# A hybrid attention and FFN layer: own tokens' squares summed ahead of one product, the norm weight folded into K's split, the first output tile stored first

## The chip, the cores and the metric

The kernel runs on the 8 cores of one Trainium2 chip. Each core takes 256 of the 2048 tokens and works without the others. The metric is the device time in microseconds of the slowest core. The engines are named TensorE (PE in the rows, PEld for its weight loads), VectorE (DVE), ScalarE (ACT), GpSimd (POOL) and SyncE (SP).

## The reference

One layer over x of 2048 x 1024 in fp32:

```python
h = rms_norm(x, norm1_w); z = h @ w_in
# z is split into q, k, v, r, low (gated linear attention) and sq, sk, sv (window attention)
x = x + concat(gla_mixer(...), swa_sink_mixer(...)) @ w_out
x = x + conv_ffn(rms_norm(x, norm2_w), w_up, conv_w, conv_b, w_down)
return rms_norm(x, final_norm_w)
def rms_norm(x, w):
    var = mean(x * x, axis=-1)
    return x * rsqrt(var + 1e-6) * w
```

What matters here are the mean of the squares of x over its 1024 features, the multiplication by `norm1_w` ahead of the K projection, and the last `rms_norm`, whose two halves of 128 tokens are the output tiles.

## The kernel before

**Work and data.** A product with fp32 accuracy is made of three products of parts: each operand x is split into `hi` (rounded by ScalarE) and `lo = x - hi` (VectorE), and the helper `three` (lines 527 to 531) issues hi x hi, hi x lo and lo x hi. Every weight chunk of 128 x 1024 of the list `CHUNKS` (`sk`, `sv`, `sq0` and so on, 96 in all) is loaded by SyncE in one stream (line 442), split by ScalarE (line 902) and VectorE (line 1197) and used by TensorE. The items `w_0`, `w_1`, ... in the orders are these splits, by number.

**The state of all earlier tokens.** Instead of handing a state from core to core, each core computes it from all earlier tokens, in 14 tiles of 128 rows. A tile i has the items `cols_i` (split of the transposed tile), `Ka_i` and `Kb_i` (projection by `wkl`, the K columns and the low-rank gate's, lines 545 to 556), `lowT_i`, `pre_i`, `cum_i` (decay) and `KXa_i` to `KXd_i`. Between these items lie the steps for the core's own 256 tokens with their 128 tokens of window: projections (`sk` to `r3`, line 602), rope, scores, spans.

**The order is written out by hand.** `ORDER` (lines 121 to 162) has one list for each engine, and each engine works through its own list strictly in order, waiting on semaphores inside of the items. TensorE's list begins `Ka_0 Kb_0 rstd sk sv lowT_0 sq0 pre_0 sq1 rope_sk Ka_1`; ScalarE's begins `wkl0 wkl1 cols_0 wkl2 wkl3 h0 square0 square1 w2 w_0 h1 w_1 rows_0 w_2 rstd Kb_0 sk w_3`; VectorE's is in the diff. A step alternates between two PSUM banks, and the next user of a bank waits until it is free.

**The mean square of the own tokens.** x of the core lies transposed, 8 chunks of features by 384 tokens. `square0` and `square1` (ScalarE, line 976) square four chunks each, once their halves `x_own` have landed. TensorE's item `rstd` (lines 589 to 594) multiplies each of the eight squared chunks by a matrix of ones into one bank, so that each partition holds the sum over all features; each of these plain fp32 products is two instructions in the trace. VectorE's item `rstd` (line 1264) makes `msq` of it, ScalarE's item `rstd` takes ln and exp, VectorE's `newton` sharpens it, and from `sv` on the products are scaled by it (line 1276). ScalarE's `h0`, `h1` (line 985) and VectorE's `h_lo0`, `h_lo1` (line 1306) split x times `norm1`, which `sk` and the others multiply by.

**K's weights.** `wkl` is loaded in four parts of two chunks (line 425). For each part VectorE multiplies it by `norm1` in place (items `wkln`, line 1500), ScalarE rounds it (`wkl`, line 1100), and VectorE subtracts (`wkl`, line 1506); TensorE's first tile waits for each pair (line 552).

**The first loads.** GpSimd issues its list `loads` (line 122), with `own0` and `own1` for the two halves of x. SyncE issues the four parts of `wkl`, waits for the first row tile (line 428), and then issues the stream.

**The end.** The last sums stand in `kx_ps`, two banks of 512 columns for each of the two output tiles. ScalarE squares each with a sum (line 1167). VectorE's `y_norm(b)` (line 1638) multiplies bank b by the final norm weight into `fin[0]` or `fin[1]`, `add_eps(t)` (line 1642) adds the two half sums, GpSimd takes the power -0.5 (line 523, semaphore `fin_rstd`). ScalarE scales `fin[0][:, 0:512]` (line 1172) and `fin[1][:, 0:384]` (line 1174) and stores the latter itself; VectorE scales the rest, the second tile's first (lines 1655 and 1657); SyncE stores the second tile's rest and then the whole first tile (lines 444 and 446).

Of the kernel before, what the change touches and what calls it, by code (L numbers as in the profile page):

```python
# [88 lines left out]
for name, width in (("norm1", KD), ("norm2", KD), ("onorm", 1), ("cb", 2 * NF), ("cw", 3 * 2 * NF), ("sinks", SH)):  # L89
# [13 lines left out]
    square0 square1 newton h0 h1 h_lo0 h_lo1 rope sine gate_w lowb q_first diff levels0 levels1 levels2 levels3 mult times0 times1 times2 times3  # L103
# [8 lines left out]
def stage(item):  # L112
# [38 lines left out]
        wkln0 wkl0 wkln1 wkln2 wkl1 wkln3 wkl2 wkl3 cols_0 h_lo0 rope w_0 h_lo1 w_1 rstd tables w_2 Kb_0 newton sv  # L151
        w_3 sine gate_w cols_1 rope_sk pre_0 w_4 glo_0 low rope_sq0 cum_0 Kb_1 rows_0 cols_2 w_5 rope_sq1 rope_sq2
        pre_1 w_6 glo_1 w_7 rows_1 cum_1 rows_2 Kb_2 k0 cols_3 score1_0 pre_2 glo_2 rope_sq3 Kb_3 cum_2 rows_3
        cols_4 pre_3 glo_3 k1 cum_3 w_8 q_first w_9 Kb_4 score1_1 rows_4 score0 cols_5 pre_4 glo_4 lowb q0 w_10
        rows_5 Kb_5 q1 cum_4 cols_6 w_11 pre_5 w_12 glo_5 gk norm0 cum_5 w_13 Kb_6 w_14 cols_7 pre_6 rows_6 w_15
        glo_6 w_16 r0 norm1 cum_6 Kb_7 cols_8 rows_7 r1 pre_7 w_17 glo_7 Kb_8 rows_8 cum_7 cols_9 r3 r2 pre_8
        levels0 glo_8 mult cum_8 levels1 Kb_9 times0 cols_10 pre_9 levels2 glo_9 rows_9 cum_9 span0 times1 Kb_10
        cols_11 score2_0 pre_10 rows_10 glo_10 w_18 times2 cum_10 Kb_11 cols_12 rows_11 span1 levels3 pre_11 glo_11
        score2_1 span2 Kb_12 cum_11 span3 norm2 span4 cols_13 times3 pre_12 glo_12 span5 rows_12 span6 Kb_13 cum_12
        rows_13 pre_13 w_19 glo_13 w_20 w_21 cum_13 span7 span8 sums w_22 w_23 w_24  # L160
# [4 lines left out]
def program(nc, t_in, out):  # L165
    sems = {}

    def sem(name):
        if name not in sems:
            sems[name] = nc.alloc_semaphore(name=name)  # L170
        return sems[name]
# [249 lines left out]
    with nc.Block() as block:  # L421
        @block.sync
        def _(sp):
# [102 lines left out]
        def _(pe):  # L526
# [15 lines left out]
            def prefix(name, i):  # L542
                u = i % 2
                bank = (a_ps, r_ps)[u]
                if name in ("Ka", "Kb"):
# [1239 lines left out]
```

## Time and profile before

| | us |
|---|---|
| median of 3 runs | 477.12 |
| lowest and highest of them | 465.1 and 500.4 |
| the profiled execution, its own time | 464.73 |
| its span, from the first to the last instruction, slowest core (core 3) | 462.9 |
| the spans of the 8 cores | 456.4 to 462.9 |

The profile is one execution. All times in its rows are microseconds from the start of the core's span. TensorE's busy times are modelled at the ends of products, so two products that follow one another overlap in the rows; the difference between two starts is what a product takes.

### The profile page before, as it was taken

Reading aid. Unit: us, or ns where it says so; the run is one execution under the profiler, and the core shown is the slowest. Engines: PE = TensorE matmul, PEld = TensorE weight load, DVE = VectorE, ACT = ScalarE, POOL = GpSimd, SP = SyncE. Lnnn points to the kernel's source line nnn. Section 1 sums busy time; section 2 is a strip of 40 time slices with the busy share of each in tenths; the row PEclk is TensorE's granted clock in tenths of the full one; section 3 lists DMA queues with packets and bytes.
Section 4 is the critical chain, followed back from the end, with each engine's and each line's share of the span. In section 5 each row is a group of like instructions: output and inputs, shape, how many; then the busy total and the mean of one; then the engine's idle time right before and its main releaser. Section 6 shows DMA issues by size and latency. Waiting matters only on the chain.

```text
span 462.9 us, 8201 instructions; the slowest of 8 cores (456.4 to 462.9 us)
## 1 busy us (share of the span) xinstructions
PE 427.1 (92%) x3146; PEld 396.1 (86%) x3146; DVE 350.1 (76%) x635; ACT 281.1 (61%) x500; POOL 55.3 (12%) x95
## 2 busy tenths in 40 slices
PE   0669999999999999898999999999999999999993
PEld 0559999889999896796988999999999999999992
DVE  3758795778685899878666878888788788788764
ACT  2658655657875777678654666655556556556533
POOL 6010123220222223210001300000000000000000
PEclk9979999999999999979999999999999999999998
DMA  8975143353355422210563835565555555556102
GB/s 217 252 268 168 62 181 137 137 182 118 118 177 181 138 92 92 93 45 2 183 270 104 308 121 185 183 188 183 185 183 184 183 182 184 183 182 193 36 0 91
DMA packets 19846, 71.44 MB, mean 154 GB/s; under 512 B 2259, under 2 KB 2403, under 8 KB 19808
## 3 DMA queue, kind: packets, MB, share of 16 engines
q1 hardware_dynamic: 14688, 52.30, 33.9%
q0 software_dynamic: 4976, 18.42, 12.4%
q8 instruction: 25, 0.41, 0.4%
q10 hardware_dynamic: 144, 0.20, 0.1%
q14 instruction: 13, 0.11, 0.1%
HBM read 69.86 MB, written 1.05 MB: 153 GB/s over the span
## 4 chain that ended last, share of the span: by engine, by line
PE 74%; DVE 7%; DMA 7%; ACT 6%; issue 3%; POOL 2%; DVEq 0%; ACTq 0%; POOLq 0%
PE own_ps L529 8%; PE own_ps L530 8%; PE own_ps L531 8%; PE kx_ps L529 7%; PE kx_ps L531 7%; PE kx_ps L530 7%; DMA x_rows_raw<-in_x_rows 5%; PE r_ps L529 4%; PE a_ps L529 4%; PE r_ps L531 4%; PE r_ps L530 4%; PE a_ps L531 4%; PE a_ps L530 4%; DMA w_raw<-in_stream 2%; PE own_ps L676 1%
## 5 line engine op out<-in xcount | busy, mean ns | idle before, releaser
L1197 DVE TENSOR_TENSOR w_split<-w_raw,w_split 128x1024 fp32r<-128x1024 f32 x96 | 116.8, 1218 | 9.4 <-ACT w_split L902 9.3
L902 ACT ACTIVATE w_split<-w_raw 128x1024 fp32r<-128x1024 f32 x96 | 100.3, 1047 | 6.2 <-DMA w_raw<-in_stream 6.1
L529 PE MATMUL own_ps<-h_hi,w_split 128*128 128x258 f32 (+1 forms) x320 | 92.9, 290 | 4.7 <-DVE w_split L1197 4.2
L530 PE MATMUL own_ps<-h_lo,w_split 128*128 128x258 f32 (+1 forms) x320 | 92.3, 288 | 0.0
L531 PE MATMUL own_ps<-h_hi,w_split 128*128 128x258 f32 (+1 forms) x320 | 92.2, 288 | 0.0
L529 PEld LDWEIGHTS own_ps<-h_hi,w_split 128*128 128x128 f32 x320 | 61.3, 192 | 6.3 <-DVE w_split L1197 4.8
L530 PEld LDWEIGHTS own_ps<-h_lo,w_split 128*128 128x128 f32 x320 | 61.3, 191 | 0.4
L531 PEld LDWEIGHTS own_ps<-h_hi,w_split 128*128 128x128 f32 x320 | 61.1, 191 | 0.0
L529 PE MATMUL kx_ps<-kd_hi,x_rows_hi 128*128 128x256 f32 x112 | 34.1, 305 | 2.4 <-DVE kd_lo L1257 2.1
L1142 ACT ACTIVATE conv_gate<-gate_scaled,params 128x256 f32<-128x256 f32 x22 | 13.2, 602 | 37.4 <-DVE gate_scaled L1590 37.4
L529 PE MATMUL kx_ps<-w_split,gated_hi 128*128 128x512 f32 x88 | 34.7, 395 | 0.5 <-DVE gated_lo L1623 0.5
L530 PE MATMUL kx_ps<-w_split,gated_hi 128*128 128x512 f32 x88 | 34.8, 395 | 0.0
L531 PE MATMUL kx_ps<-w_split,gated_lo 128*128 128x512 f32 x88 | 34.8, 395 | 0.0
L531 PE MATMUL kx_ps<-kd_hi,x_rows_lo 128*128 128x256 f32 x112 | 32.1, 286 | 0.0
L530 PE MATMUL kx_ps<-kd_lo,x_rows_hi 128*128 128x256 f32 x112 | 32.0, 286 | 0.0
L529 PE MATMUL a_ps<-wkl_hi,x_cols_hi 128*128 128x272 f32 x56 | 17.5, 313 | 15.4 <-DVE x_cols_lo L1213 15.4
L1146 ACT ACTIVATE conv_up<-up_scaled,params 128x256 f32<-128x256 f32 x22 | 13.3, 602 | 28.8 <-DVE up_scaled L1590 28.7
L529 PEld LDWEIGHTS kx_ps<-kd_hi,x_rows_hi 128*128 128x128 f32 x112 | 21.7, 194 | 4.8 <-DVE kd_lo L1257 2.9
L529 PE MATMUL a_ps<-h_hi,w_split 128*128 128x258 f32 x88 | 25.3, 288 | 0.0
L530 PE MATMUL a_ps<-h_lo,w_split 128*128 128x258 f32 x88 | 24.9, 284 | 0.0
L531 PE MATMUL r_ps<-h_hi,w_split 128*128 128x258 f32 x88 | 24.9, 283 | 0.0
L531 PE MATMUL a_ps<-h_hi,w_split 128*128 128x258 f32 x88 | 24.9, 283 | 0.0
(390 smaller groups left out, 1143.5 us busy)
## 6 DMA issues: line engine op xcount, KB each, us to landing
w_raw<-in_stream SPq DMA_DIRECT2D x96, 512.0 KB, 4.4
x_cols_raw<-in_x_cols POOLq DMA_DIRECT2D x14, 512.0 KB, 4.7
x_rows_raw<-in_x_rows POOLq DMA_DIRECT2D x14, 512.0 KB, 4.1
x_own<-in_x_own POOLq DMA_DIRECT2D x2, 768.0 KB, 13.9
wkl_raw<-in_wkl SPq DMA_DIRECT2D x4, 272.0 KB, 5.5
masks_in<-in_masks POOLq DMA_DIRECT2D x1, 512.0 KB, 18.0
final_norm<-in_final_norm_w POOLq DMA_DIRECT2D x1, 512.0 KB, 4.7
out_dram<-fin SPq DMA_DIRECT2D x1, 512.0 KB, 3.6
```

Source lines behind the costliest of these rows:

```text
L529: pe.matmul(dst, lhs[0], rhs[0], start=first, stop=False, skip_group_check=check)
L530: pe.matmul(dst, lhs[0], rhs[1], start=False, stop=False, skip_group_check=check)
L531: return pe.matmul(dst, lhs[1], rhs[0], start=False, stop=last, skip_group_check=check)
L676: last = pe.matmul(second(o, w), kq[r, l, c], second(kq[r, l, c], w), start=True, stop=True)
L902: act.activation(w_parts[slot(n)][0], w_raws[slot(n)][:], ACT.Copy).then_inc(sem("w_hi"), 1)
L1142: act.activation(cg[u][:], zg[u][:, 2:MIX], ACT.Identity, scale=cw[:, 2, c:c + 1], bias=cb[:, c:c + 1]).then_inc(sem("gate_tap"), 1)
L1146: act.activation(cu[u][:], zu[u][:, 2:MIX], ACT.Identity, scale=cw[:, 2, NF + c:NF + c + 1], bias=cb[:, NF + c:NF + c + 1]).then_inc(sem(" ...
L1197: dve.tensor_tensor(lo, w_raws[slot(n)][:], hi.bitcast(F32), ALU.subtract).then_inc(sem("w_lo"), 1)
```

## The change

Three edits:

1. *Sum of squares.* VectorE gets two items. `sqs0`, behind `rope`, adds squared chunks 2 and 3 to chunks 0 and 1. `sqs1`, behind `w_1`, adds chunks 6 and 7 to 4 and 5, then these two to the first two, then the second to the first, and signals `xo_sum`. TensorE's item `rstd` waits for it and multiplies this one chunk by the ones. TensorE's and ScalarE's lists are as before.
2. *K's weights.* The items `wkln` are gone. ScalarE rounds each chunk of 272 columns with the scale `norm1`, straight from what was loaded, and VectorE computes raw times `norm1` minus `hi` in one operation for each chunk. TensorE's first tile waits for each chunk.
3. *The end.* VectorE scales the first tile's second half right after `add_eps(1)`, ahead of the last `y_norm`; SyncE stores the whole first tile and then the second half of the second; the border of the second tile's two stores moves from 384 to 512.

```diff
@@ ORDER, "dve" (its first lines)
-        wkln0 wkl0 wkln1 wkln2 wkl1 wkln3 wkl2 wkl3 cols_0 h_lo0 rope w_0 h_lo1 w_1 rstd tables w_2 Kb_0 newton sv
-        w_3 sine gate_w cols_1 rope_sk pre_0 w_4 glo_0 low rope_sq0 cum_0 Kb_1 rows_0 cols_2 w_5 rope_sq1 rope_sq2
+        wkl0 wkl1 wkl2 wkl3 cols_0 h_lo0 rope sqs0 w_0 h_lo1 w_1 sqs1 rstd tables w_2 Kb_0 newton sv w_3 sine
+        gate_w cols_1 rope_sk pre_0 w_4 glo_0 low rope_sq0 cum_0 Kb_1 rows_0 cols_2 w_5 rope_sq1 rope_sq2 pre_1 w_6
...
@@ SyncE, the end
-            sp.wait_ge(sem("fin1"), 1)
-            sp.dma_start(out[P:2 * P, 384:], fin[1][:, 384:]).then_inc(sem("store"), 16)
             sp.wait_ge(sem("fin0"), 2)
             sp.dma_start(out[0:P, :], fin[0][:]).then_inc(sem("store"), 16)
+            sp.wait_ge(sem("fin1"), 1)
+            sp.dma_start(out[P:2 * P, 512:], fin[1][:, 512:]).then_inc(sem("store"), 16)
@@ TensorE
-                            pe.wait_ge(sem("wkl_lo"), k // 2 + 1)
+                            pe.wait_ge(sem("wkl_lo"), k + 1)
...
                     pe.wait_ge(sem("const_load"), 16)
-                    for k in range(KD):
-                        pe.wait_ge(sem("xo_sq"), 2 * k // KD + 1)
-                        last = pe.matmul(bank(item)[:, 0:KEYS], ones, own_sq[:, k, :], start=(k == 0), stop=(k == KD - 1))
+                    pe.wait_ge(sem("xo_sum"), 1)
+                    last = pe.matmul(bank(item)[:, 0:KEYS], ones, own_sq[:, 0], start=True, stop=True)
                     last.then_inc(done, 1)
@@ ScalarE
-                    act.wait_ge(sem("wkl_n"), q + 1)
-                    ks = slice(2 * q, 2 * q + 2)
-                    act.activation(wkl_hi[:, ks], wkl_raw[:, ks], ACT.Copy).then_inc(sem("wkl_hi"), 1)
+                    act.wait_ge(sem(f"wkl_load{q}"), 16)
+                    act.wait_ge(sem("param_load"), 16)
+                    for k in (2 * q, 2 * q + 1):
+                        act.activation(wkl_hi[:, k], wkl_raw[:, k], ACT.Copy, scale=norm1[:, k:k + 1]
+                                       ).then_inc(sem("wkl_hi"), 1)
...
-            act.activation(fin[1][:, 0:384], fin[1][:, 0:384], ACT.Copy, scale=frs[:, 1:2]
+            act.activation(fin[1][:, 0:512], fin[1][:, 0:512], ACT.Copy, scale=frs[:, 1:2]
                            ).then_inc(sem("fin_first"), 1)
             act.wait_ge(sem("fin_first"), 1)
-            act.dma_start(out[P:2 * P, 0:384], fin[1][:, 0:384]).then_inc(sem("store"), 16)
+            act.dma_start(out[P:2 * P, 0:512], fin[1][:, 0:512]).then_inc(sem("store"), 16)
@@ VectorE
+                elif item == "sqs0":
+                    dve.wait_ge(sem("xo_sq"), 1)
+                    did(dve.tensor_tensor(own_sq[:, 0:2], own_sq[:, 0:2], own_sq[:, 2:4], ALU.add))
+                elif item == "sqs1":
+                    dve.wait_ge(sem("xo_sq"), 2)
+                    did(dve.tensor_tensor(own_sq[:, 4:6], own_sq[:, 4:6], own_sq[:, 6:8], ALU.add))
+                    did(dve.tensor_tensor(own_sq[:, 0:2], own_sq[:, 0:2], own_sq[:, 4:6], ALU.add))
+                    dve.tensor_tensor(own_sq[:, 0], own_sq[:, 0], own_sq[:, 1], ALU.add).then_inc(sem("xo_sum"), 1)
...
-                if item.startswith("wkln"):
-                    q = int(item[4])
-                    ks = slice(2 * q, 2 * q + 2)
-                    dve.wait_ge(sem(f"wkl_load{q}"), 16)
-                    dve.tensor_tensor(wkl_raw[:, ks], wkl_raw[:, ks], norm1[:, ks].unsqueeze(2).to_broadcast([P, 2, KL]),
-                                      ALU.mult).then_inc(sem("wkl_n"), 1)
-                elif item.startswith("wkl"):
+                if item.startswith("wkl"):
                     q = int(item[3])
-                    ks = slice(2 * q, 2 * q + 2)
-                    dve.wait_ge(sem("wkl_hi"), q + 1)
-                    dve.tensor_tensor(wkl_lo[:, ks], wkl_raw[:, ks], wkl_hi[:, ks].bitcast(F32), ALU.subtract
-                                      ).then_inc(sem("wkl_lo"), 1)
+                    for k in (2 * q, 2 * q + 1):
+                        dve.wait_ge(sem("wkl_hi"), k + 1)
+                        dve.scalar_tensor_tensor(out=wkl_lo[:, k], in0=wkl_raw[:, k], scalar=norm1[:, k:k + 1],
+                                                 in1=wkl_hi[:, k].bitcast(F32), op0=ALU.mult, op1=ALU.subtract
+                                                 ).then_inc(sem("wkl_lo"), 1)
...
             add_eps(1)
+            dve.wait_ge(sem("fin_rstd"), 1)
+            dve.wait_ge(sem("y_norm"), 2)
+            dve.tensor_scalar(fin[0][:, 512:], fin[0][:, 512:], frs[:, 0:1], None, ALU.mult).then_inc(sem("fin0"), 1)
             y_norm(3)
             dve.wait_ge(sem("fin_rstd"), 2)
             dve.wait_ge(sem("y_norm"), 4)
-            dve.tensor_scalar(fin[1][:, 384:], fin[1][:, 384:], frs[:, 1:2], None, ALU.mult).then_inc(sem("fin1"), 1)
-            dve.wait_ge(sem("fin_rstd"), 1)
-            dve.tensor_scalar(fin[0][:, 512:], fin[0][:, 512:], frs[:, 0:1], None, ALU.mult).then_inc(sem("fin0"), 1)
+            dve.tensor_scalar(fin[1][:, 512:], fin[1][:, 512:], frs[:, 1:2], None, ALU.mult).then_inc(sem("fin1"), 1)
```

## Rows read from the trace of the kernel before

**Rows 1.** Busy time and share of each engine over the span, core 3.

```profile
PE 427.1 (92%) x3146; PEld 396.1 (86%) x3146; DVE 350.1 (76%) x635; ACT 281.1 (61%) x500; POOL 55.3 (12%) x95
```

**Rows 2.** Windows of core 3: length, busy of five engines, clock, DMA, GB/s.

```profile
30.00:35.00 5.00, 5.00 (x16) 5.00 (x17) 4.30 (x10) 4.63 (x8) 1.78 (x3) 0.50 0.32 131
...
41.00:240.00 199.00, 190.95 (x1541) 176.62 (x1539) 156.44 (x300) 136.61 (x279) 38.01 (x62) 0.98 0.36 127
```

**Rows 3.** Cores: first to last instruction, and mean granted clock.

```profile
core 0: 461.5 us, clock 0.988
...
core 3: 462.9 us, clock 0.981
```

**Rows 4.** The chain of waits, core 3, 0 to 60: start, length, what.

```profile
18.64 8.77 DMA w_raw<-in_stream
```

**Rows 5.** Timeline of TensorE, core 3: start, length, line, what [idle before].

```profile
15.41 0.60 PE L529 MATMUL a_ps<-wkl_hi,x_cols_hi 128*128 128x272 f32 x1 [15.41 <-DVE x_cols_lo L1213]
...
18.65 0.28 PE L531 MATMUL a_ps<-wkl_hi,x_cols_lo 128*128 128x272 f32 x1
...
19.91 5.74 PE L593 MATMUL own_ps<-x_own_square,consts 128*128 128x384 f32 x16
29.80 0.69 PE L529 MATMUL own_ps<-h_hi,w_split 128*128 128x384 f32 x1 [4.16 <-DVE w_split L1197]
...
35.85 0.34 PE L530 MATMUL own_ps<-h_lo,w_split 128*128 128x384 f32 x1
...
40.88 0.27 PE L559 MATMUL a_ps<-consts,low_aug 128*128 128x128 f32 x1
```

**Rows 6.** Timeline of core 0 at the same place, VectorE and TensorE.

```profile
35.17 0.55 DVE L1264 TENSOR_SCALAR mean_square<-own_ps 128x384 f32<-128x384 f32 x1
...
41.06 0.27 PE L559 MATMUL a_ps<-consts,low_aug 128*128 128x128 f32 x1
```

**Rows 7.** Timeline of VectorE, core 3, 0 to 50 us.

```profile
7.05 0.72 DVE L1500 TENSOR_TENSOR wkl_raw<-wkl_raw,params 128x544 f32<-128x544 f32 x1
...
28.52 1.23 DVE L1197 TENSOR_TENSOR w_split<-w_raw,w_split 128x1024 fp32r<-128x1024 f32 x1 [4.42 <-ACT w_split L902]
...
32.67 1.22 DVE L1197 TENSOR_TENSOR w_split<-w_raw,w_split 128x1024 fp32r<-128x1024 f32 x1
33.81 0.55 DVE L1264 TENSOR_SCALAR mean_square<-own_ps 128x384 f32<-128x384 f32 x1
...
41.16 0.56 DVE L1276 TENSOR_TENSOR z_sv<-own_ps,rstd_own 128x384 f32<-128x384 f32 x1 [1.01 <-PE own_ps L531]
```

**Rows 8.** Timeline of ScalarE, core 3, 0 to 50 us.

```profile
14.26 2.13 ACT L985 ACTIVATE h_hi<-x_own,params 128x384 fp32r<-128x384 f32 x4 [0.89 <-DMA x_own<-in_x_own]
...
21.27 1.49 ACT L976 ACTIVATE x_own_square<-x_own 128x1536 f32<-128x1536 f32 x1 [3.49 <-DMA x_own<-in_x_own]
```

**Rows 9.** TensorE's waits, 40 to 240: total us, times, longest.

```profile
PE kx_ps L529 <- DVE kd_lo L1257: 2.1, 3, 0.9
PE own_ps L676 <- DVE intra L1429: 1.8, 1, 1.8
```

**Rows 10.** Timeline of the end, core 3: ScalarE, VectorE, SyncE.

```profile
456.95 0.72 ACT L1172 ACTIVATE fin<-fin,final_rstd 128x512 f32<-128x512 f32 x1
...
457.08 0.68 DVE L1638 TENSOR_TENSOR fin<-kx_ps,final_norm 128x512 f32<-128x512 f32 x1
...
457.82 0.61 ACT L1174 ACTIVATE fin<-fin,final_rstd 128x384 f32<-128x384 f32 x1 [0.15 <-POOL final_rstd L523]
...
458.34 0.48 DVE L1657 TENSOR_SCALAR fin<-fin,final_rstd 128x512 f32<-128x512 f32 x1
...
458.85 0.43 SPq L446 DMA_DIRECT2D out_dram<-fin  x1
```

**Rows 11.** Stores: issue, KB each, us from issue to landing.

```profile
out_dram<-fin SPq DMA_DIRECT2D x1, 512.0 KB, 3.6
out_dram<-fin SPq DMA_DIRECT2D x1, 320.0 KB, 2.6
```

More of the change, by code:

```diff
@@ L102 @@
 NO_PRODUCTS = STATE + [w + n for w in ("exp", "norm") for n in "012"] + """
-    square0 square1 newton h0 h1 h_lo0 h_lo1 rope sine gate_w lowb q_first diff levels0 levels1 levels2 levels3 mult times0 times1 times2 times3
+    square0 square1 sqs0 sqs1 newton h0 h1 h_lo0 h_lo1 rope sine gate_w lowb q_first diff levels0 levels1 levels2 levels3 mult times0 times1 times2 times3
     """.split()
@@ L150 @@
     "dve": """
-        wkln0 wkl0 wkln1 wkln2 wkl1 wkln3 wkl2 wkl3 cols_0 h_lo0 rope w_0 h_lo1 w_1 rstd tables w_2 Kb_0 newton sv
-        w_3 sine gate_w cols_1 rope_sk pre_0 w_4 glo_0 low rope_sq0 cum_0 Kb_1 rows_0 cols_2 w_5 rope_sq1 rope_sq2
[L153 to L160, printed above, removed]
+        wkl0 wkl1 wkl2 wkl3 cols_0 h_lo0 rope sqs0 w_0 h_lo1 w_1 sqs1 rstd tables w_2 Kb_0 newton sv w_3 sine
+        gate_w cols_1 rope_sk pre_0 w_4 glo_0 low rope_sq0 cum_0 Kb_1 rows_0 cols_2 w_5 rope_sq1 rope_sq2 pre_1 w_6
+        glo_1 w_7 rows_1 cum_1 rows_2 Kb_2 k0 cols_3 score1_0 pre_2 glo_2 rope_sq3 Kb_3 cum_2 rows_3 cols_4 pre_3
+        glo_3 k1 cum_3 w_8 q_first w_9 Kb_4 score1_1 rows_4 score0 cols_5 pre_4 glo_4 lowb q0 w_10 rows_5 Kb_5 q1
+        cum_4 cols_6 w_11 pre_5 w_12 glo_5 gk norm0 cum_5 w_13 Kb_6 w_14 cols_7 pre_6 rows_6 w_15 glo_6 w_16 r0
+        norm1 cum_6 Kb_7 cols_8 rows_7 r1 pre_7 w_17 glo_7 Kb_8 rows_8 cum_7 cols_9 r3 r2 pre_8 levels0 glo_8 mult
+        cum_8 levels1 Kb_9 times0 cols_10 pre_9 levels2 glo_9 rows_9 cum_9 span0 times1 Kb_10 cols_11 score2_0
+        pre_10 rows_10 glo_10 w_18 times2 cum_10 Kb_11 cols_12 rows_11 span1 levels3 pre_11 glo_11 score2_1 span2
+        Kb_12 cum_11 span3 norm2 span4 cols_13 times3 pre_12 glo_12 span5 rows_12 span6 Kb_13 cum_12 rows_13 pre_13
+        w_19 glo_13 w_20 w_21 cum_13 span7 span8 sums w_22 w_23 w_24
     """.split(),
```

## The prediction

> **What bounds the kernel now.** I read the engines' shares first, then the cores, then the chain of waits of the slowest core, then each engine's timeline at the places that the change touches. TensorE is busy 427.1 of 462.9 us [rows 1], and from 41 to 240 us it stands idle for 199.00 - 190.95 = 8.05 us only [rows 2]: whatever delays TensorE ahead of 41 us is likely to be still there at the end. The cores don't wait for each other; the slowest, core 3, sets the time, with core 0 only 1.4 us behind it [rows 3]. Most of its 35.8 us without a product lie at the two ends. In front the chain is not TensorE's but the transfers': SyncE, which waits for the first row tile, issues the stream's first chunk at 18.64, it lands 8.77 later at 27.4, ScalarE and VectorE split it, and `sk` starts at 29.80 [rows 4]. Ahead of `sk` stand, in TensorE's fixed order, `Ka_0`, `Kb_0` and the sum of squares `rstd`; all three are done by 25.6 (29.80 less the idle 4.16 us ahead of it) [rows 5]. So the first question for each edit is not how much work it saves ahead of 29.80, but whether TensorE is still free at 29.80.
>
> **Part 1, the sum of squares.** The change removes 14 of the 16 instructions of line 593. In core 3 the 16 took 5.74 us, 0.36 each, from 19.91 on [rows 5]. They end 4.16 us before anything follows them, so taking them out gives nothing. What is added is on VectorE: `sqs0` behind `rope`, and `sqs1` behind `w_1`. `sqs0` is one addition of 768 elements a partition. An fp32 product of two tensors took 0.56 us at 384 elements (`z_sv`) and 1.22 at 1024 (`w_split`) [rows 7], which gives 0.56 + 384/640 x 0.66 = 0.95 us at 768. Behind `rope`, VectorE is free for 4.42 us, from 24.1 to 28.52 [rows 7]: `sqs0` costs nothing there (if that cover were gone, 0.95).
>
> `sqs1` is the step that decides. VectorE's order is `w_0 h_lo1 w_1 sqs1 rstd`. It waits neither for data nor for room, since the squares are ready at 22.8 [rows 8], but it stands in the queue behind `w_1`, and `w_1` ends with the start of the next instruction at 33.81 (where `mean_square` now starts) [rows 7]. From there: 0.95 + 0.95 + 0.56 for the three additions, each of which waits for the one before: 33.81 + 2.46 = 36.27, and with the signals between them I take 36.4. TensorE's order has not been changed: `rstd` stands ahead of `sk`. So `sk`, `sv` and all that follows now wait for an instruction that VectorE reaches only after two weight splits, and `sk`'s own operands, ready at 29.8, wait with it.
>
> The one product that is left is two instructions of 384 columns. Before, most of it at the high level, one took 0.36 [rows 5]. Here TensorE will have been idle for some 16 us. After 4.16 us of idle the granted clock of the next stretch was 0.50, that is 1.2 GHz, and the products of `sk` went one each 0.32; when it rose to 2.4 GHz, one each 0.173 (35.85 to 40.88 for 29 of them) [rows 2, 5]. I take twice 0.64 (2 x 0.36 as a lower bound, 0.7, and 2 x 0.64 = 1.3 by the ratio of the two steps as the upper), so `sk` starts at 37.7, against 29.80: 7.9 us later.
>
> Now the end of `sv`. 48 products at the high level are 48 x 0.173 = 8.3 us, plus 0.2 for the first. The low level lasted 3.2 us (15.41 to 18.65) and some 5.8 (29.80 to shortly before 35.85) from two starts [rows 5]. Of that 1.3 falls on the `rstd` product; in the 1.9 to 4.5 that are left, each us gives 46% less work: 0.9 to 2.1 us. `sv` ends at 37.7 + 0.2 + 8.3 + 0.9 to 2.1 = 47.1 to 48.3, against 40.88: 6.2 to 7.4 us later, and I take 6.8. Core 3 paid 2.6 us for the low level before, so it loses less than the 7.9. Core 0: `mean_square` at 35.17 [rows 6], so `sk` at 39.0, `sv` done at 49.0 against 41.06, 8.0 later, and 461.5 + 8.0 = 469.5, almost level with 462.9 + 6.8 = 469.7.
>
> What of it comes back? VectorE's next items (mean square, tables, `newton`) took from 33.81 to 40.15 (41.16 less 1.01), 6.3 us; started after the product at 37.8 they end at 44.1 and are covered by `sv`. But VectorE then waits for `sv` (line 1276), as it does now by 1.01 us [rows 7], and `w_3`, `sine`, `cols_1` are queued behind it; ScalarE waits for `lowT_0`, behind `sv` as well. All three engines are locked together at `sv`, then as now. The waits of TensorE behind 41 us are for VectorE's chain (2.1 for `kd_lo`, 1.8 ahead of a span product, and smaller ones) [rows 9], work that comes after `sv`; none is for a transfer. I take 0 of it back (at most the 8.05).
>
> **Part 2, the norm weight in K's split.** Removed: VectorE's four multiplications of 544 elements, 0.72 each [rows 7]. ScalarE's four splits of 544 become eight of 272 with a scale, VectorE's four become eight scalar-tensor-tensor of 272. ScalarE took 2.13 for four scaled copies of 384, 0.53 each (L985) [rows 8], VectorE 0.56 for one fp32 operation of two tensors of 384 [rows 7]; so at most 8 x 0.53 = 4.3 on ScalarE and 8 x 0.56 = 4.5 on VectorE, which had 8 x 0.72 = 5.8. K's first product, at 15.41 [rows 5], may move by those 1.3 us earlier, or by as much later if ScalarE's part is now the slower. All of it lies ahead of an idle time that reaches from about 20 to 36.4 now, so it costs nothing at either bound.
>
> **Part 3, the end.** VectorE now scales the first tile's right half after `add_eps(1)`: 457.08 + 0.48, then the last `y_norm` 0.68 to 458.2, then 0.48 for the second tile's half, ready near 458.8. ScalarE's first half is done at 457.67, so SyncE issues the 512 KB at 457.7 instead of 458.85. ScalarE's second piece grows from 384 to 512 columns, 0.61 to 0.72, and is ready to be issued near 458.6; SyncE's last 256 KB at 458.8 [rows 10]. The last store, 512 KB, took 3.6 us from 458.85 to 462.45; the one of 320 KB took 2.6 [rows 10, 11]. So the first tile lands at 457.7 + 3.6 = 461.3, and the last 256 KB, alone, at 458.8 + 2.6 = 461.4, 1.05 earlier than the end now. As they overlap with the first tile's, I take 0.8, with 0.3 (they land one behind the other) and 1.2 (the whole shift of the first issue) as bounds.
>
> By row, shrinking the last store from 512 to 320 KB shortened its landing by 1.0 us. The Trainium skill, "DMA: Bandwidth & Descriptors" (section "Anatomy of one DMA — SWDGE (gpsimd) path"), states of another queue's transfers that each carries a fixed part of about 2.0 us, mostly completion, whatever its size; by that rule the last store of 256 KB can't land before 460.8, and the end would come 1.6 earlier at most. The trace agrees so far: 320 KB took 2.6, and 512 KB not 1.6 times as long.
>
> **The sum.** 462.9 + 6.8 - 0.8 = 468.9 for the span; the profiled execution took 464.73, 1.8 more than its span, so 470.7 us, 6.0 us or 1.3% slower than 464.73. The median of the runs shown, 477.12, is 12.4 above that execution (465.1 is the lowest). A median that stands as far above its own profile would be 483; the range's high end takes that in.
>
> **The rivals.** (a) *Nothing is late:* the sums end before the first weights. Then the time is 464.73 - 0.8 = 463.9. For it: the squares are ready at 22.8, and VectorE is idle for 4.42 us ahead of 28.52. Against it: the written order; it would need `sqs1` ahead of `w_0`. 6%. (b) *Given back, not slower:* TensorE's delay is eaten by its own waits between 41 and 240 us, because VectorE arrives there with less backlog. It decides from 6.0 us given back (6.8 - 0.8) of the 8.05 that there are; with all of it the time is 464.7 + 6.8 - 8.05 - 0.8 = 462.7. For it: VectorE is free for 3 us before `sv` ends. Against it: those waits are for work behind `sv`. 5%. (c) *Slower by over 2%:* the clock stays at 1.2 GHz through `sk` and `sv`, after 16 us of idle. 48 x (0.32 - 0.173) = 7.1 us: `sv` ends at 53.3, 12.4 later, and the time is 464.7 + 12.4 - 0.8 = 476.3. It decides where the low level lasts over 11.7 us of `sk` and `sv` (5.4 / 0.46). For it: the longer idle; against: it lasted 3.2 and 5.8 us in the two stretches shown. 10%. (d) *The end gives nothing*, so that a part of the change doesn't do what it says: 471.5, inside the forecast.
>
> **How the numbers follow.** The forecast has 79%, its own range 468.5 to 473.5 (core 3's 6.2 to core 0's 8.6, the end's 0.3 to 1.2), with 6% of it in a tail beyond 474, where the slowest core meets its first chunk later. 2% or 9.3 us is about what a measurement of this kernel can tell from no change. Slower: (c) and the tail, 0.16. Faster: 0.02. Within 2%: 0.82. The range, 463.5 to 484, holds (a), the forecast and (c) and leaves out only (b)'s low end.
>
> **What would show it.** In the profile after: two instructions instead of 16 at the sum of squares, started near 36.4 behind three additions of 0.95, 0.95 and 0.56; TensorE idle from about 20 to 36; `sk` near 37.7 at steps of 0.32; `sv` done near 47.7 with VectorE waiting 3 us for it; 41 to 240 us with the same 8 us of waits; a first store of 512 KB issued near 1.1 us ahead of the last. Wrong would be: `sk` at 30, or a VectorE that has no idle time ahead of `sv`, or TensorE's waits behind `sv` shorter by more than 1 us.

## The result, and the profile after

The changed kernel took 475.55 us (median of 5 runs, 474.96 to 477.32). Beside it the kernel before took 465.62 us (median of 5). Some executions of every kernel are in a slower state, in which the cores of one or both dies show a lower granted clock; the ratios, the intervals, the means and the times of the experiments below are taken over the other executions alone. By these the ratio of the two kernels is 1.0229, with a 95% interval from 1.0199 to 1.0259. Forecast was 470.7 us, 6.0 above the profiled execution of before; measured were some 10 us. The direction was right, and the size was too small by 4 us.

The cores of the profiled execution after (first to last instruction, mean granted clock of TensorE):

```profile
core 0: 470.9 us, clock 0.967
core 1: 473.2 us, clock 0.964
...
core 3: 469.3 us, clock 0.971
...
core 5: 463.5 us, clock 0.978
```

The slowest is core 1 now, not core 3 [rows 3], and each core's clock is lower than any of the two shown there. VectorE's timeline in core 1, which answers to [rows 7]:

```profile
25.80 0.95 DVE L1270 TENSOR_TENSOR x_own_square<-x_own_square 128x768 f32<-128x768 f32 x1
30.64 1.23 DVE L1198 TENSOR_TENSOR w_split<-w_raw,w_split 128x1024 fp32r<-128x1024 f32 x1 [3.90 <-ACT w_split L901]
...
34.72 1.22 DVE L1198 TENSOR_TENSOR w_split<-w_raw,w_split 128x1024 fp32r<-128x1024 f32 x1
35.85 0.95 DVE L1273 TENSOR_TENSOR x_own_square<-x_own_square 128x768 f32<-128x768 f32 x1
36.84 0.96 DVE L1274 TENSOR_TENSOR x_own_square<-x_own_square 128x768 f32<-128x768 f32 x1
37.83 0.56 DVE L1275 TENSOR_TENSOR x_own_square<-x_own_square 128x384 f32<-128x384 f32 x1
40.19 0.56 DVE L1265 TENSOR_SCALAR mean_square<-own_ps 128x384 f32<-128x384 f32 x1 [1.80 <-PE own_ps L592]
...
50.16 0.56 DVE L1285 TENSOR_TENSOR z_sv<-own_ps,rstd_own 128x384 f32<-128x384 f32 x1 [3.64 <-PE own_ps L531]
```

`sqs0` (L1270) lies in idle time. The three additions of `sqs1` (L1273 to L1275) stand behind the split of `w_1` and end 7.75 us after the split of `w_0` began. TensorE in core 1 [rows 5]:

```profile
38.53 1.62 PE L592 MATMUL own_ps<-x_own_square,consts 128*128 128x384 f32 x2 [17.61 <-DVE x_own_square L1275]
...
49.88 0.27 PE L559 MATMUL a_ps<-consts,low_aug 128*128 128x128 f32 x1
```

and the chain of waits at that place (start, length, what):

```profile
38.53 1.62 PE own_ps L592 x2
40.15 0.32 PE own_ps L529
```

It waits 17.61 us for the last addition, does one product in two instructions, and only then starts `sk` (L529), although the operands of `sk`'s first products have been there for some 8 us. `sv` is done at 49.88. The windows of the same core, as in [rows 2] (length, busy of five engines, clock, DMA share, GB/s):

```profile
39.00:44.00 5.00, 5.00 (x17) 4.39 (x17) 3.34 (x15) 1.34 (x3) 0.39 (x1) 0.56 0.31 107
44.00:50.00 6.00, 6.00 (x37) 5.96 (x36) 2.45 (x5) 4.04 (x6) 0.00 (x0) 1.00 0.26 90
50.00:240.00 190.00, 181.28 (x1462) 168.54 (x1461) 147.62 (x287) 127.21 (x262) 38.20 (x62) 0.97 0.34 116
```

The granted clock is near its half level, 1.2 GHz, for the first 3 us of `sk` and full for the rest of it and for `sv`. Behind `sv` TensorE stands idle for 190.00 - 181.28 = 8.7 us, where [rows 2] had 8.05: nothing was given back. The end (starts, and the page's stores: KB, us to landing), as in [rows 10, 11]:

```profile
468.69 0.35 SPq L444 DMA_DIRECT2D out_dram<-fin  x1
...
469.79 0.34 SPq L446 DMA_DIRECT2D out_dram<-fin  x1
```

```profile
out_dram<-fin SPq DMA_DIRECT2D x1, 512.0 KB, 2.7
...
out_dram<-fin SPq DMA_DIRECT2D x1, 256.0 KB, 3.0
```

The whole first tile is issued 1.10 us ahead of the last store, and the last store is the small one.

### The profile page after: what moved, and what is told of

Same layout as the page of the kernel before. It is cut to its first block, busy times and chain, and to the rows that moved or that the text cites. A ratio compares the mean times of both kernels' runs of the same rounds, so it can differ in the third digit from the quotient of the medians.

```text
span 473.2 us, 8187 instructions; the slowest of 8 cores (463.5 to 473.2 us)
## 1 busy us (share of the span) xinstructions
PE 423.4 (89%) x3132; PEld 394.3 (83%) x3132; DVE 351.5 (74%) x639; ACT 282.3 (60%) x504; POOL 57.7 (12%) x95
## 4 chain that ended last, share of the span: by engine, by line
PE 72%; DMA 8%; DVE 8%; ACT 6%; issue 3%; POOL 2%; DVEq 0%; ACTq 0%; POOLq 0%
PE own_ps L529 8%; PE own_ps L530 8%; PE own_ps L531 8%; PE kx_ps L529 7%; PE kx_ps L531 7%; PE kx_ps L530 7%; DMA x_rows_raw<-in_x_rows 6%; PE r_ps L529 4%; PE a_ps L529 4%; PE r_ps L531 4%; PE r_ps L530 4%; PE a_ps L531 3%; PE a_ps L530 3%; DMA w_raw<-in_stream 2%; ACT x_rows_hi L918 1%
## 5 line engine op out<-in xcount | busy, mean ns | idle before, releaser
L1198 DVE TENSOR_TENSOR w_split<-w_raw,w_split 128x1024 fp32r<-128x1024 f32 x96 | 116.8, 1217 | 10.4 <-ACT w_split L901 10.2
L529 PE MATMUL own_ps<-h_hi,w_split 128*128 128x258 f32 (+1 forms) x320 | 92.9, 290 | 0.4 <-issue 0.4
L529 PEld LDWEIGHTS own_ps<-h_hi,w_split 128*128 128x128 f32 x320 | 61.0, 191 | 1.7 <-issue 1.2
L529 PE MATMUL kx_ps<-kd_hi,x_rows_hi 128*128 128x256 f32 x112 | 34.6, 309 | 3.0 <-DVE kd_lo L1258 2.6
L529 PE MATMUL kx_ps<-w_split,gated_hi 128*128 128x512 f32 x88 | 34.7, 395 | 0.5 <-DVE gated_lo L1627 0.5
L529 PE MATMUL a_ps<-wkl_hi,x_cols_hi 128*128 128x272 f32 x56 | 17.6, 314 | 16.1 <-DVE x_cols_lo L1214 16.1
L529 PEld LDWEIGHTS kx_ps<-kd_hi,x_rows_hi 128*128 128x128 f32 x112 | 22.1, 197 | 5.5 <-DVE kd_lo L1258 3.7
L529 PE MATMUL a_ps<-h_hi,w_split 128*128 128x258 f32 x88 | 25.3, 288 | 0.0
L523 POOL TENSOR_TENSOR final_rstd<-final_ms,minus_half 128x1 f32<-128x1 f32 x2 | 1.3, 646 | 194.9 <-DVE final_ms L1646 194.9
L529 PEld LDWEIGHTS a_ps<-wkl_hi,x_cols_hi 128*128 128x128 f32 x56 | 11.3, 201 | 16.5 <-DVE x_cols_lo L1214 16.1
## 6 DMA issues: line engine op xcount, KB each, us to landing
masks_in<-in_masks POOLq DMA_DIRECT2D x1, 512.0 KB, 18.7
```

What stands on the lines that cost most here:

```text
L523: pool.tensor_tensor(frs[:, t:t + 1], fms[:, 2 * t:2 * t + 1], nhalf[:], ALU.pow).then_inc(sem("fin_rstd"), 1)
L529: pe.matmul(dst, lhs[0], rhs[0], start=first, stop=False, skip_group_check=check)
L1198: dve.tensor_tensor(lo, w_raws[slot(n)][:], hi.bitcast(F32), ALU.subtract).then_inc(sem("w_lo"), 1)
```

## How the runs were compared

A theory about 2 us needs a finer measure than the slowest of eight cores. For each kernel, *mean core* is the mean span of its eight cores, averaged over the runs that the comparison uses; *slowest* is the mean of the longest span. Two columns come from the timelines of the eight cores of the one profiled execution: *front*, from the first split of `w_0` on VectorE to the first L559 product behind `sv` on TensorE (28.52 to 40.88 in [rows 5, 7], 30.64 to 49.88 above), and *waits*, TensorE's waits in the 112 us behind that. *Clock* is the granted clock from 16 to 29 us. All three are means over the cores. The standard error of a mean core is 0.1 us for before and 0.2 to 0.6 for the others. Two limits of the front: it starts with the split of `w_0`, so it doesn't see what makes that split itself start later, and it stems from one execution of each kernel.

| kernel | ratio to before (95%) | mean core | slowest | runs | front | waits | clock |
|---|---|---|---|---|---|---|---|
| before | | 460.7 | 464.0 | 68 | 11.1 | 2.1 | 1.00 |
| the change | 1.0229 (1.0199-1.0259) | 469.1 | 474.0 | 5 | 18.9 | 2.4 | 0.81 |
| e11, again | 1.0201 (1.0174-1.0229) | 469.8 | 473.3 | 5 | 18.7 | 3.2 | 0.83 |
| e2, part 1 alone | 1.0225 (1.0181-1.0269) | 470.2 | 473.9 | 3 | 19.2 | 3.3 | 0.84 |
| e3, part 3 alone | 1.0003 (0.9982-1.0025) | 460.1 | 463.6 | 10 | 11.3 | 2.6 | 1.00 |
| e4, parts 2 and 3 | 0.9993 (0.9972-1.0015) | 460.2 | 463.7 | 7 | 10.9 | 2.7 | 1.00 |
| e1, sums early | 1.0065 (1.0022-1.0107) | 463.0 | 467.2 | 4 | 11.3 | 3.6 | 0.82 |
| e7, early, filled | 1.0004 (0.9975-1.0032) | 460.7 | 464.5 | 8 | 10.7 | 2.5 | 1.00 |
| e12, sums behind w_0 | 1.0093 (1.0065-1.0121) | 465.4 | 468.6 | 6 | 15.2 | 3.0 | 0.85 |
| e8, sk first | 1.0086 (1.0060-1.0113) | 464.5 | 468.1 | 10 | 13.6 | 3.7 | 0.81 |
| e9, sk first, filled | 1.0066 (1.0040-1.0092) | 463.0 | 467.1 | 7 | 13.6 | 2.5 | 1.00 |
| e5, the change, filled | 1.0137 (1.0098-1.0177) | 466.5 | 469.8 | 3 | 17.8 | 2.3 | 1.00 |
| e10, one product | 1.0048 (1.0019-1.0077) | 462.4 | 466.5 | 8 | 11.9 | 3.4 | 0.83 |
| e6, more products | 0.9989 (0.9966-1.0012) | 459.9 | 463.1 | 10 | 10.9 | 2.6 | 1.00 |

## Which part costs the time: e2, e3, e4

**e2** is the kernel before with part 1 alone:

```diff
-cols_0 h_lo0 rope w_0 h_lo1 w_1 rstd
+cols_0 h_lo0 rope sqs0 w_0 h_lo1 w_1 sqs1 rstd
...
-                    for k in range(KD):
-                        pe.wait_ge(sem("xo_sq"), 2 * k // KD + 1)
-                        last = pe.matmul(bank(item)[:, 0:KEYS], ones, own_sq[:, k, :], start=(k == 0), stop=(k == KD - 1))
+                    pe.wait_ge(sem("xo_sum"), 1)
+                    last = pe.matmul(bank(item)[:, 0:KEYS], ones, own_sq[:, 0], start=True, stop=True)
```

> The kernel before with the sum of squares alone changed (parts 2 and 3 left as before). Theory A: all of the loss is here: 0.7 us slower than the changed kernel (the end's gain missing), so ratio about 1.024, w_0 to the end of sv 19 us. Rival C (part 2 costs some of it, by a later K): ratio 1.018 or less.

**e3** is the kernel before with part 3 alone (the stores' border at 512, the first tile's scaling ahead of the last `y_norm`, its store first):

```diff
-            sp.wait_ge(sem("fin1"), 1)
-            sp.dma_start(out[P:2 * P, 384:], fin[1][:, 384:]).then_inc(sem("store"), 16)
             sp.wait_ge(sem("fin0"), 2)
             sp.dma_start(out[0:P, :], fin[0][:]).then_inc(sem("store"), 16)
+            sp.wait_ge(sem("fin1"), 1)
+            sp.dma_start(out[P:2 * P, 512:], fin[1][:, 512:]).then_inc(sem("store"), 16)
...
```

> The kernel before with the end alone changed. Theory A: from the start of ScalarE's last four squares to the end of the span 8.2 to 8.4 us instead of 9.0 (the forecast's term 0.8), time 0.7 us less, not to be told from no change. Rival: the smaller last store lands no sooner, 9.0.

**e4** is the changed kernel with part 1 undone (e2's diff backwards).

> The change without its part 1: the eight products over the squared chunks are back, part 2 (norm weight within K's split) and part 3 (end of the kernel) stay. Theory A (part 2 costs and gives nothing, part 3 gives 0.7 us on every core, which the spread of the eight cores nearly hides): spans as with the end alone, mean of the cores about 460.1 us, time 464.5 to 465.5 us, ratio to before 0.997 to 1.001. Rival B (part 2 has a share in the loss, by K's first product or by the landing of the first w chunk coming later): mean of the cores 462 us or more, ratio 1.004 or more.

e2 took 475.13 us, all of the loss. e4 took 465.72 us, the time of before, and its mean core equals e3's within 0.1 us, with an error of 0.3: part 2 costs and gives nothing that can be measured here. From the first of the last squares to the end the cores take 8.9 to 9.0 us before and 8.2 to 8.4 with part 3: 0.7 us, real in each core and in e3's mean core, and hardly to be seen in a ratio.

## Is it the wait: e1 and e12

**e1** is the changed kernel with the sums moved up on VectorE, ahead of the first weight split:

```diff
-cols_0 h_lo0 rope sqs0 w_0 h_lo1 w_1 sqs1 rstd
+cols_0 h_lo0 rope sqs0 sqs1 w_0 h_lo1 w_1 rstd
```

> The changed kernel with sqs1 moved ahead of w_0 in VectorE's list, so that the sums are done before the first weights are split. Theory A (nearly all of the 10 us is TensorE's rstd, which stands ahead of sk, waiting for VectorE's queue): the slowest core's span falls from 473 to 461 to 464, within 0.5% of the kernel before; sk starts again within 0.3 us of w_0's end. What is left over the kernel before is only the clock: all cores start sk at 1.2 GHz, w_0 to the end of sv takes 11.3 to 12.6 us instead of 11.1 on average. Rival B (the low clock around 200 us, which was longer in the changed kernel, makes a third of the 10 us by itself, whatever the front does): it stays over 466.

469.14 us, ratio 1.0065. The stall is gone; VectorE and TensorE in the slowest core, core 0:

```profile
28.14 0.56 DVE L1275 TENSOR_TENSOR x_own_square<-x_own_square 128x384 f32<-128x384 f32 x1
28.62 1.22 DVE L1198 TENSOR_TENSOR w_split<-w_raw,w_split 128x1024 fp32r<-128x1024 f32 x1
```

```profile
28.85 1.62 PE L592 MATMUL own_ps<-x_own_square,consts 128*128 128x384 f32 x2 [7.46 <-DVE x_own_square L1275]
...
40.23 0.27 PE L559 MATMUL a_ps<-consts,low_aug 128*128 128x128 f32 x1
```

The product runs while `w_0` is being split, and the front is back at 11.3 us. But the mean core is still 2.3 us above before, which a kernel without the wait should not be, and the slowest core stayed over the 466 us of rival B. Two things can make this: the clock, and the sums themselves. In six of the eight cores VectorE goes from the last addition to the split of `w_0` without idle time, as above, and over the cores that split starts at 29.6 us on average, against 28.3 in e4, which the front doesn't show. e7 below separates the two.

**e12** moves the sums up by two places only, behind the first weight split:

```diff
-sqs0 w_0 h_lo1 w_1 sqs1 rstd
+sqs0 w_0 sqs1 h_lo1 w_1 rstd
```

> The changed kernel with the second group of sums (sqs1) one place of three earlier on VectorE: behind w_0's split and ahead of h_lo1, instead of behind h_lo1 and w_1. Theory A (the stall is the time from w_0's split to the last sum plus what follows; each place that the sums move up gives its own time back): the sums end 3.9 us behind the start of w_0's split instead of 7.2, w_0 to the end of sv 15.3 to 16.3 us against 18.9, mean of the cores 465.5 to 467 us, time 470 to 473 us, ratio 1.010 to 1.016. Rival B (sk then waits for h_lo1, which comes 3 us later, instead of for the sums, and sv for w_1's split): w_0 to the end of sv 17 us or more, mean of the cores 467.5 us or more, ratio 1.017 or more.

470.56 us, front 15.2 us. The rows of core 6, the slowest:

```profile
30.35 1.23 DVE L1198 TENSOR_TENSOR w_split<-w_raw,w_split 128x1024 fp32r<-128x1024 f32 x1 [4.33 <-ACT w_split L901]
...
33.47 0.56 DVE L1275 TENSOR_TENSOR x_own_square<-x_own_square 128x384 f32<-128x384 f32 x1
33.95 2.20 DVE L1315 SCALAR_TENSOR_TENSOR h_lo<-x_own,params,h_hi 128x384 fp32r<-128x384 f32 x4
```

```profile
34.17 1.62 PE L592 MATMUL own_ps<-x_own_square,consts 128*128 128x384 f32 x2 [12.54 <-DVE x_own_square L1275]
...
45.13 0.27 PE L559 MATMUL a_ps<-consts,low_aug 128*128 128x128 f32 x1
```

The sums end 3.7 us after `w_0`'s split starts instead of 7.75, and the mean front falls by 3.7 (18.9 to 15.2). The stall is priced by the place in VectorE's queue, as the prediction had it. Front, mean core and ratio came out a little lower than expected (the mean core 465.4 against 465.5 to 467).

## What is left when the wait is gone: e5, e10, e7

**e5** is the changed kernel with 20 products ahead of the wait whose result nobody reads; they repeat `ones` times a chunk of `x_own`:

```diff
+                    for k in range(20):
+                        pe.wait_ge(sem(f"xo_load{k % KD // (KD // 2)}"), 16)
+                        pe.matmul(bank(item)[:, 0:KEYS], ones, xo[:, k % KD, :], start=True, stop=True)
                     pe.wait_ge(sem("xo_sum"), 1)
```

> The changed kernel with 20 extra plain products of the loaded x into the bank of rstd, thrown away, ahead of the wait for the sums: TensorE is busy from 20 to about 33.5 instead of idle. The wait stays. Theory A with the clock as the smaller part: the clock is at 2.4 GHz when sk starts, w_0 to the end of sv falls from 19.0 to 16.5 to 17.5 us, and the time falls by 1.5 to 2.5 us against the changed kernel. Rival (the clock in front costs nothing, all of the delay is the wait): no change, 19.0.

471.53 us: more work for TensorE, and less time, by 3.0 us of the mean core (469.5 over both sets of the change, 466.5 here), where 1.5 to 2.5 were expected. TensorE and the windows of its core 2:

```profile
20.42 13.06 PE L593 MATMUL own_ps<-x_own,consts 128*128 128x384 f32 x40
37.42 1.65 PE L595 MATMUL own_ps<-x_own_square,consts 128*128 128x384 f32 x2 [3.94 <-DVE x_own_square L1278]
```

```profile
21.00:38.00 17.00, 13.06 (x40) 7.53 (x39) 12.62 (x21) 8.86 (x12) 4.21 (x4) 0.95 0.64 225
39.00:44.00 5.00, 5.00 (x20) 5.00 (x19) 4.43 (x17) 1.34 (x3) 0.00 (x0) 0.59 0.34 110
```

The products keep the clock up while they run. Where 3.94 us of idle were left in front of the wait's end, as here, it fell again. Over the cores the front is 17.8 us, 1.1 less than in the change and longer than the expected 16.5 to 17.5; the rest of the 3.0 us lies outside of the front.

**e10** takes the other side: the kernel before, with TensorE's short work and no sums anywhere. The product goes over the first squared chunk alone; the sum over the other seven is left out, so `rstd_own` has other values.

```diff
-                    for k in range(KD):
-                        pe.wait_ge(sem("xo_sq"), 2 * k // KD + 1)
-                        last = pe.matmul(bank(item)[:, 0:KEYS], ones, own_sq[:, k, :], start=(k == 0), stop=(k == KD - 1))
+                    pe.wait_ge(sem("xo_sq"), 2)
+                    last = pe.matmul(bank(item)[:, 0:KEYS], ones, own_sq[:, 0, :], start=True, stop=True)
```

> The kernel before with one edit: the product of rstd goes over the first squared chunk alone, and the other seven products and the sum over their chunks are left out; VectorE adds nothing. So TensorE has the short work of the changed kernel and VectorE the work of before: no sums, no late product. Theory A (TensorE's products were also what kept its clock at 2.4 GHz into sk and sv; seven fewer of them cost 2 to 3 us although nothing waits for them): mean of the cores 462.5 to 464 us against 460.7 before, time 467.5 to 469.5 us, ratio 1.004 to 1.009, as e1. Rival B (e1's 2.3 us were the sums ahead of w_0 on VectorE): mean of the cores 460.7 us or less, ratio 0.998 to 1.001.

468.00 us, ratio 1.0048 (1.0019 to 1.0077). Seven products fewer, nothing waits for anything new, and the mean core is 1.7 us later, a little less than theory A's 2 to 3. Two windows of its slowest core, core 1:

```profile
16.00:29.00 13.00, 6.55 (x26) 5.21 (x26) 8.18 (x17) 5.30 (x7) 0.00 (x0) 0.81 0.97 325
29.00:45.00 16.00, 12.94 (x65) 12.91 (x66) 11.93 (x28) 14.21 (x21) 2.98 (x4) 0.73 0.43 151
```

In the kernel before the same windows have mean clocks of 1.00 and 0.93 over the cores. Here 0.83 and 0.82.

**e7** is e1 with eight such discarded products ahead of the product of `rstd` (e5's diff with 8 for 20):

> The changed kernel with the sums moved ahead of w_0 on VectorE (as in e1), and eight products over x_own, thrown away, ahead of the product of rstd: TensorE does the work of before and one product more, VectorE the sums. Theory A (the 2.3 us by which the mean core of e1 lies over that of before are TensorE's low clock in sk and sv and what follows from it): mean of the cores 460.0 to 461.0 us, time 464 to 466 us, ratio 0.997 to 1.001, w_0 to the end of sv 10.6 to 11.5 us. Rival B (they are the three sums that stand ahead of w_0's split on VectorE, whatever the clock): mean of the cores 462.5 us or more, ratio 1.005 or more.

465.86 us, ratio 1.0004, mean core 460.7, that of before. The clock from 16 to 29 us is back at 1.00. So the 2.3 us between e1 and e7 are the clock. The sums ahead of `w_0`, which are in both, cost about 0.6 (e7's 460.7 against e4's 460.2, with an error of 0.3; here too the split of `w_0` starts late, at 29.4 on average), and that part is hidden in the comparison with before by what part 3 gives. Rival B of e1, the low clock around 200 us, is out: from 190 to 220 us e7's clock is as low as e1's (0.90 and 0.89; 0.92 before), and yet its mean core is that of before. TensorE's eight products had been the sum of squares and, besides, what held its clock until `sk`.

**e6** asks whether more of it helps: e4 with five discarded products ahead of the eight.

> Parts 2 and 3, the eight products, and five more ahead of them over x_own whose result is thrown away (about 3.6 us of TensorE work in its idle time ahead of the first w chunk). Theory A (what the products did beside the sum was to keep TensorE's clock at 2.4 GHz for sk and sv; part of it was lost even in the kernel before, as core 3's first product of sk at half clock shows): from w_0's split to the end of sv 10.6 to 10.9 us on all cores, against 10.6 to 12.4 before, mean of the cores 459.0 to 459.7 us, time 462.5 to 464.5 us, ratio 0.994 to 0.999. Rival B (the five products end behind the landing on cores where the chunk lands early, and sk waits for them): 11.5 us or more on those cores, ratio 1.000 to 1.004.

The window from 29 to 45 us is at full clock in all cores now (0.96 in e4), and the mean core is 459.9: 0.2 us under e4, inside its error. The mean front stays at 10.9. 465.20 us, ratio 0.9989 (0.9966 to 1.0012): not faster by anything that can be measured here, and less than theory A had. What little clock is still missing there costs too little to be seen.

## Is it TensorE's order: e8 and e9

**e8** leaves the sums as late as in the change and puts `sk` ahead of the product that waits:

```diff
@@ TensorE's list
-Ka_0 Kb_0 rstd sk sv lowT_0
+Ka_0 Kb_0 sk rstd sv lowT_0
@@ ScalarE's list
-w_1 rows_0 w_2 rstd Kb_0 sk w_3
+w_1 rows_0 w_2 sk rstd Kb_0 w_3
```

> The changed kernel with two orders altered: TensorE computes sk ahead of the product of rstd (sk rstd sv), and ScalarE evicts sk ahead of its square root (w_2 sk rstd Kb_0). The sums on VectorE stay as late as in the change, behind w_1. Theory A (the loss is that sk stands behind rstd in TensorE's list, not that the sums are late): sk starts when w_0 and h_lo1 are there, about 33 us, the 7 to 8 us are gone but for the low clock of TensorE: w_0 to the end of sv 12 to 14 us, mean of the cores 461.5 to 464 us, time 466 to 469 us, ratio 1.002 to 1.009. Rival B (whoever comes late with rstd loses the time again further on, at sv's eviction or at lowT, which need it): the end of sv early, but the mean of the cores 466 us or more, ratio 1.012 or more.

469.67 us, front 13.6: 5 of the 8 us are back though VectorE does the same additions at the same place. The mean core, 464.5, lies 0.5 above what was expected.

**e9** adds eight discarded products ahead of `sk`.

> As e8 (sk, rstd, sv on TensorE; sk evicted ahead of the square root; sums as late as in the change), with eight products over x_own, thrown away, ahead of sk. Theory A (what e8 still lost, 3.8 us of the mean core, is TensorE's clock at 1.2 GHz in sk, sv and later): w_0 to the end of sv 10.8 to 12 us against 13.6 in e8, mean of the cores 461 to 462.5 us, time 465.5 to 468 us, ratio 1.000 to 1.005. Rival B (it is the late rstd at sv's eviction and at lowT_0): w_0 to the end of sv as short, but the mean of the cores stays at 463.5 us or more, ratio 1.006 or more.

468.65 us, mean core 463.0, between the two theories. The front did not shorten at all, which theory A had wrong. TensorE in core 1, where the window from 29 to 45 us is at full clock:

```profile
28.26 0.44 PE L529 MATMUL own_ps<-h_hi,w_split 128*128 128x384 f32 x1 [1.94 <-DVE w_split L1202]
...
31.19 0.44 PE L529 MATMUL own_ps<-h_hi,w_split 128*128 128x384 f32 x1 [0.58 <-DVE h_lo L1319]
...
34.87 0.88 PE L592 MATMUL own_ps<-x_own_square,consts 128*128 128x384 f32 x2 [1.33 <-DVE x_own_square L1279]
...
40.52 0.33 PE L559 MATMUL a_ps<-consts,low_aug 128*128 128x128 f32 x1 [0.60 <-DVE low_aug L1226]
```

`sk` is done, and TensorE still waits 1.33 us for the sums, does the product (0.72: `sv`'s second step starts 0.89 after it, less one step of 0.17), and then meets a new wait of 0.60 for `low_aug`, which VectorE now reaches late: together 2.65, about the 2.5 us by which this front exceeds that of before. With the clock low (e8) TensorE works slower and waits less, 0.81 us for the sums in core 1, and then meets the same wait of 0.61 for `low_aug`, so the front is the same. What the clock gave, 1.45 us with a standard error of 0.4, lies outside of the front, and at least in part behind `sv`. TensorE's waits there, core 1 from 50 to 155 us, in e8 and then in e9:

```profile
PE r_ps L559 <- DVE low_aug L1222: 1.4, 1, 1.4
PE a_ps L559 <- DVE low_aug L1222: 1.2, 2, 0.9
PE kx_ps L529 <- DVE kd_lo L1258: 0.9, 1, 0.9
PE a_ps L567 <- DVE g_lo L1241: 0.6, 1, 0.6
```

```profile
PE a_ps L559 <- DVE low_aug L1226: 1.3, 2, 0.9
PE kx_ps L529 <- DVE x_rows_lo L1222: 0.2, 1, 0.2
```

The table shows the same over all cores: with the clock held in front these waits are 2.1 to 2.7 us, without it 3.0 to 3.7 (2.4 in one profile of the change, 3.2 in the other). The clock is full from 45 to 190 us in both groups, 0.99 at the least, so it is not a slower TensorE there but, by the releasers in the rows, a later VectorE.

**e11** is the changed kernel once more, over more runs.

> The changed kernel once more, for the spans of its cores over more runs. Theory A (the slowest core lies further over the mean core than before, because the low clock at the front and later differs more from core to core): mean of the cores 468.8 to 469.4 us, slowest 4.2 to 5.2 us over it against 3.3 before, ratio 1.0205 to 1.0245. Rival B (the 4.9 us of the first five runs were chance): slowest 3.0 to 3.8 us over the mean core, ratio 1.018 to 1.020.

475.34 us; mean core 469.8, slowest 3.4 above it. The spread falls into rival B's range: the 4.9 of the first five runs were partly chance. (The ratio lies between the two ranges, and the mean core 0.4 above both.) Over both sets, ten runs, the slowest is 4.2 above the mean core, against 3.2 over 68 runs of before.

## Why the prediction was right in direction and short in size

The wait and its place were those forecast; what failed was the sum, which was too small in three places, and one of them is a step put at nothing. The term for the front was sized on core 3 (6.8 us, measured 7.8 on the mean core). What the low clock costs outside of the front was left out, and what follows `sv` was put at 0 (measured: a loss of some 1.7). And one core was followed where the time is that of the slowest of eight (1.0 more).

The account, in mean cores: the change is at (469.1 + 469.8) / 2 = 469.5, before at 460.7, so +8.8. Part 3 gives some -0.6 (e3, e4). The rest is part 1, 469.5 - 460.2 = +9.3 against e4: of it e5 against e4 is the wait with the clock mostly held, 466.5 - 460.2 = +6.3, and the change against e5 is the clock, 469.5 - 466.5 = +3.0. The slowest core lies 4.2 above the mean core instead of 3.2, which makes 8.8 + 1.0 = +9.8 for the time. The points below cut the same loss another way, into front, end and the rest, so their numbers aren't to be added to these.

- *`sqs1` behind `w_1`, TensorE's order unchanged.* Right; e1, e12 and e8 each show it from another side. Counted from `w_0`'s split (2.12 us later in core 1 than in core 3 before), the last addition starts at 35.7 (forecast 35.7), the product at 36.4 (36.4), `sk` at 38.0 (37.7), and `sv` is done at 47.8 (47.7). The product took 1.62 us by the chain, where 1.3 was the upper bound.
- *The base of this term, +6.8, was too small.* The 47.7 is right, but 40.88 was subtracted, the end of `sv` in core 3. That core had a front of 12.4 us, the longest of all eight; the mean was 11.1. After the change all cores have 18.4 to 19.4, because the same wait and the same low clock meet every core. So the mean core lost 7.8, not 6.8. Part of what made core 3 the slowest was gone by this leveling, and another core, with a first chunk 2.1 us later, set the time. The prediction had worked out core 0's 8.0 as well, and chose core 3's. Core 3 itself came out near the forecast, 469.3 us against 468.9, but partly by luck: its front grew by the 6.8 forecast, its first split came 2.0 us earlier than before (26.55 against 28.52), and some 2.3 us were lost elsewhere. That a slowest core with a later first chunk takes the time beyond 474 is what the prediction called the tail, with 6%.
- *"I take 0 of it back".* Nothing was given back; there even was a loss behind `sv`, which the prediction didn't have: mean core +8.8 is more than front and end together, 7.8 - 0.7 = 7.1, by 1.7. In e10 and in e8 against e9 a front at low clock costs 0.8 (1.7 less the 0.9 of its front) to 1.5 us outside of the front, with more waits for VectorE behind `sv`. In the two profiles of the change these waits are 0.3 and 1.1 us above before, a part of the 1.7 only. Another part may be no loss behind `sv` at all: the first split starts at 28.5 and 28.6 us on average in these two profiles and at 27.9 before, a difference no larger than its error (0.7).
- *The idle time of 16 us costs only its own product and a piece of `sk`.* That removing 14 instructions "gives nothing" is right for the time that they took, and wrong for what they held: it costs. e10 prices it at 1.7 us, e7 against e1 at 2.3. The part in front (0.9 in e10) was in the forecast under another name, as the low clock of a TensorE that has been idle for 16 us; the part outside of the front was not. The clock rule of the Trainium skill bears on it ("TensorE: Matmul & The Clock Gate", section "HAM oscillation — how this bites in real kernels"): where a wait for data is long enough for the clock to be throttled, the work behind it starts at half rate, and the extra time is half of the time throttled. The trace agrees in front (0.56 in the window from 39 to 44, with `sk`'s steps of 0.32 us, and 0.17 once the clock was full); what was lost outside of the front comes on top.
- *Part 2, 0.* Right (e4). *Part 3, -0.8.* Right: -0.7 in the traces, with the first tile issued 1.10 us ahead.
- *The rivals.* (a) and (b) fell: the sums were late, and nothing came back. (c), the low clock throughout `sk` and `sv`, gives about the measured time, 476.3, by a cause that wasn't there: from 44 to 50 us the clock was 1.00. (Its threshold was worked out wrong: 9.3 + 0.8 less the 5.3 that the wait alone costs is 4.8, which is 10.4 us of low level and not 11.7.)
- *The slowest of eight.* The forecast followed one core. The slowest of eight cores lies 3 to 4 us above the mean one, and the change widened that by about 1 us. Where each core's first chunk lands has a share in this: the first split starts between 26.2 and 29.9 us before. The median of the changed kernel stands 0.6 us above its own profiled execution (474.96), not 12.4 as that of the runs shown ahead of the prediction, so the high end of the range had no use.

What stays open: why VectorE is later behind `sv` when TensorE's front ran at the low clock (the waits are shown, their cause isn't), and where the rest of the 1.7 us is lost. And 1.0 of spread rests on ten runs. A second stretch of low clock, about 190 to 220 us, is in most cores of every kernel (mean 0.89 to 0.95 there); whether the change lengthens it could not be told from chance.

## What to carry to other kernels

An instruction moved from an idle engine to another one costs what stands ahead of it in that queue, and everything behind its consumer in the consumer's own order waits along: price the place, not the instruction. Work in idle time ahead of the critical product may hold TensorE's clock; before it is taken out as free, ask at which clock what follows will start. And with cores that don't wait for each other, take a delay from the mean core and add the spread, since the slowest core's own stall may be what made it the slowest.

## What was unexpected of the hardware

- Seven products of 0.72 us fewer on TensorE, with no other edit, made the kernel 0.5% slower (e10); twenty useless ones more made the change 3.0 us faster on the mean core (e5).
- The product of `rstd` in its two instructions took 1.62 us after 17.61 us without work, as after 12.54 (e12) and 7.46 (e1) and nearly as after 3.94 (1.65, e5), and 0.88 at most with the clock held (e9); by line 593 it is 2 x 0.36 = 0.72 [rows 5]. How long the idle time was made no difference in these four rows.
- The last store, of 256 KB, took 3.0 us to land while the 512 KB issued 1.10 us before it took 2.7; before, 512 KB took 3.6 behind 320 KB with 2.6 [rows 11]. By these rows the size alone doesn't set how long a store takes to land.
